# First attention of a three-layer transformer: twelve head pairs in one pipeline, the compressed branch inside it, norms applied at the output projection

## The edit

The 16 causal and 8 banded head passes of the first layer become twelve pairs in the pair pipeline that the later layers use: four banded pairs first, then eight causal ones. Banded heads read at most two key blocks, and their sink is a column of its own in the scores, so maximum and sum include it. Scores use four banks in two pairs where the other pipelines use five, because bank 7 belongs to the compressed branch, whose steps are hung into rounds 1 to 22 as hooks on each engine. The queries of a pair lie in one tile on two halves of the partitions; the staging copies by GpSimd go. Results stay feature-major, so the transposes of the old norm go: gains are applied while splitting into hi and lo, the sums of squares come from one-column matmuls, and the two inverse roots multiply the two halves of the output projection after it. Its first two weight slabs are multiplied in rounds 49 and 54 of the pipeline.

```diff
--- before
+++ after
...
@@ -396,11 +400,12 @@
             w1 = A["cmp_w1"][0, kv]
             sp_group(e, ph["cmp"].g0 + kv,
                      [[(0, cols(w1, 0, 256, slice(4 * s, 4 * s + 4)))] for s in range(4)], 256)
-        gain_load(e, 1, at("cmp_f", 2))
-        gain_load(e, 2)
-        with e.Fori(0, 2) as c:
-            sp_group(e, c + ph["out1"].g0, two_kt(A["w_out"][0], c * W, W))
-        gain_load(e, 3, at("n1_xn", NT))
+        for c in range(2):
+            slabs = two_kt(A["w_out"][0], c * W, W)
+            sp_group(e, ph["out1"].g0 + c, slabs[2:] + slabs[:2])
+            if c == 0:
+                gain_load(e, 2, at("first_x", 12))
+                gain_load(e, 3, at("first_add", 8))
...
+    FIVE_BANKS = ((0, 1), (2, 3), (7, 0), (1, 2), (3, 7))
...
-        def __init__(self, name, soft, pairs, rooms):
+        def __init__(self, name, soft, pairs, rooms, banded=0, ring=FIVE_BANKS, drain=8):
             self.name, self.soft, self.pairs, self.rooms = name, soft, pairs, rooms
+            self.banded, self.ring = banded, ring
             self.steps = 4 * pairs
-            self.rounds = range(self.steps + 8)
+            self.rounds = range(self.steps + drain)
+        def banks(self, g):
+            return self.ring[g % len(self.ring)]
+        def first_key(self, g):
+            return max(0, 2 - g % 4) if g < 4 * self.banded else 0
+        def keys(self, g):
+            return 4 - g % 4 - self.first_key(g)
+        def read(self, g):
+            return self.keys(g) * P + (g < 4 * self.banded)
+        def prob(self, g, x):
+            return band_prob_at(g, x) if g < 4 * self.banded else prob_at(g, x)
+        def scaled_round(self, p):
...
+    first = Pairs("first", 12, 12, first_rooms, 4, FOUR_BANKS, 10)
+    def home(p):
+        return 4 + p if p < 4 else (p - 4) // 2
+    def ends(p):
+        return p < 4 or p % 2 == 1
+    ENDS = [p for p in range(12) if ends(p)]
...
+        def added(p):
+            k = home(p)
+            e.wait_ge(*at("first_x", p + 1))
+            e.wait_ge(*at("cat_fin", k + 1))
+            if p > 4:
+                e.wait_ge(*at("first_add", p - 4))
+            e.tensor_tensor(mixed[:, k, :], mixed[:, k, :], o_sb[:, p % 2, :], ALU.add).then_inc(sem("first_add"), 1)
+        def squared(p):
+            k = home(p)
+            if p < 4:
+                e.wait_ge(*at("first_x", p + 1))
+                dst = swa_sq[:, p, :]
+            else:
+                e.wait_ge(*at("first_add", p - 3))
+                e.wait_ge(*at("first_lo", 4))
+                e.wait_ge(*at("first_ss", 4))
+                dst = mixed[:, 4 + k, :]
+            e.tensor_tensor(dst, mixed[:, k, :], mixed[:, k, :], ALU.mult).then_inc(sem("first_sq"), 1)
+        for r in first.rounds:
+            for p in range(12):
+                if r == 4 * p + 5:
+                    widened(p)
+            if r in slabs:
+                split_slab(e, *slabs[r], SLAB)
+            for p in range(12):
+                if 4 <= p < 11 and r == first.scaled_round(p) + 1:
+                    added(p)
+                if ends(p) and r == first.scaled_round(p) + (1 if p < 4 or p == 11 else 2):
+                    squared(p)
...
+    def first_scores(e, p, i, b):
+        q, v = home(p), p - 4
+        if p < 4:
+            k, k0 = 4 + p // 2, max(0, i - 1)
+        else:
+            k, k0 = 2 * (v % 2) + v // 4, 0
+        n = (i + 1 - k0) * P
+        if p < 4:
+            for x, r in enumerate(HALVES):
+                e.matmul(bank(b[x], 1, n), first_row[r, :], sink[r, 2 * p + x:2 * p + x + 1], start=True, stop=True)
+        for x, r in enumerate(HALVES):
+            e.matmul(bank(b[x], n), qp[r, q, i * P:(i + 1) * P], kk[r, k, k0 * P:(i + 1) * P], start=True, stop=False)
+        if p < 4 and k0 < i:
+            half_masks(e, b, 0, band, band_x, False)
+        return half_masks(e, b, n - P, causal, causal_x)
...
+    def pe_cat(e):
...
+        def scores(half):
+            if half == 0:
+                e.wait_ge(*at("cmp_out", 1))
+            else:
+                e.wait_ge(*at("cat_m", 1))
+            for i in (2 * half, 2 * half + 1):
+                for k in range(4):
+                    m = e.matmul(bank(7, 2 * CMP, i % 2 * 8 * CMP + k * 2 * CMP), qp[:, k, i * P:(i + 1) * P],
+                                 kct[:, k // 2, :, :], start=True, stop=True)
+            m.then_inc(sem("cat_s"), 1)
...
+        def values(k):
+            if k == 0:
+                e.wait_ge(*at("cat_pt", 2))
+            else:
+                e.wait_ge(*at("cat_fin", k))
+            gq, j = k // 2, k % 2
+            e.matmul(bank(7), vbd[:, gq, j * P:(j + 1) * P], cat_t[:, :, gq * P:(gq + 1) * P],
+                     start=True, stop=True).then_inc(sem("cat_o"), 1)
+        def square_sums(j):
+            e.wait_ge(*at("first_sq", j + 1))
+            if j == 0:
+                e.wait_ge(*at("cat_fin", 4))
+            if j == 4:
+                e.wait_ge(*at("first_var", 1))
+            src = swa_sq[:, j, :] if j < 4 else mixed[:, j, :]
+            for t in range(NT):
+                m = e.matmul(bank(7, 1, 4 * (j // 4) + t), src[:, t * P:(t + 1) * P], one[:, 0:1],
+                             start=j % 4 == 0 and t == 0, stop=j % 4 == 3 and t == 3)
+            m.then_inc(sem("first_ss"), 1)
+        hooks = {1: turned_layer, 3: second_layer, 5: lambda: scores(0), 7: lambda: scores(1), 11: lambda: turned(0),
+                 13: lambda: turned(1)}
+        for k in range(4):
+            hooks[15 + 2 * k] = lambda k=k: values(k)
+            hooks[24 + k] = lambda k=k: square_sums(k)
+        for k in range(3):
+            hooks[34 + 8 * k] = lambda k=k: square_sums(4 + k)
+        hooks[57] = lambda: square_sums(7)
+        hooks[49] = lambda: out1_slab(e, 0, 0)
+        hooks[54] = lambda: out1_slab(e, 0, 1)
+        return hooks
+    OUT1_KTS = ((4, 5), (6, 7), (0, 1), (2, 3))
...
+    def out1_free(e, c, s, t):
+        if s == 0 and c == 0 and t == 0:
+            e.wait_ge(*at("first_p", 96))
+        if s == 0 and c == 1:
+            e.wait_ge(*at("out1_scaled", t + 1))
+        if s == 2 and c == 0 and t == 3:
+            e.wait_ge(*at("first_var", 2))
+        if s == 2 and c == 1:
+            e.wait_ge(*at("out1_sum", t + 1))
+    def out1_slab(e, c, s):
+        out1_there(e, c, s)
+        for t in range(NT):
+            out1_free(e, c, s, t)
+            m = out1_tile(e, c, s, t)
+        m.then_inc(slab_used, 1)
...
+    def pe_out1(e, turn_next, when):
+        for c, s in ((0, 2), (0, 3), (1, 0), (1, 1)):
+            out1_slab(e, c, s)
+        for pair in ((0, 1), (2, 3)):
+            for s in (2, 3):
+                if pair[0] == 0:
+                    out1_there(e, 1, s)
+                for t in pair:
+                    out1_free(e, 1, s, t)
+                    m = out1_tile(e, 1, s, t)
+                if pair[0] == 2:
+                    m.then_inc(slab_used, 1)
+                    for t in when.get(s, ()):
+                        turn_next(t)
...
-        e.wait_ge(*at("cmp_ht", 1))
-        for x in range(2):
-            m = e.matmul(bank(3, 62, 0, HD), w2_sb[:, 0, x, :], chid_t[:, 0, x, :], start=x == 0, stop=x == 1)
-        m.then_inc(sem("cmp_kv"), 1)
-        for hd in range(2):
-            for x in range(2):
-                m = e.matmul(bank(hd, HD, 0, NCB), chid_t[:, 1, x, hd * NCB:(hd + 1) * NCB], w2_sb[:, 1, x, :],
-                             start=x == 0, stop=x == 1)
-        m.then_inc(sem("cmp_kv"), 1)
-        e.wait_ge(*at("cmp_out", 1))
...
-        m.then_inc(sem("cat_s"), 1)
-        for i in range(NT):
-            e.wait_ge(*at("cat_p", i // 2 + 1))
-            for x in range(2):
-                m = e.transpose(bank(6 + i // 2, P, (i % 2 * 2 + x) * P), cat_e[:, i, x * P:(x + 1) * P], ident[:, :])
-            if i % 2:
-                m.then_inc(sem("cat_tp"), 1)
-        for i in range(NT):
-            e.wait_ge(*at("cat_pt", 1 if i < 2 else 2))
-            for x in range(2):
...
-        pe_out(e, "out1", "n1_lo", turn("n1"), turn("n3"), {3: (0, 1)})
+            if kv == 0:
+                pe_turn(e, "in1", plan, 4, [at("in1_copy", 20), at("in1_tok", 20)])
+        pe_pair_attend(e, first, first_scores, first_value,
+                       [at("in1_tpa", 9), at("in1_tpd", 9), at("in1_copy", 20), at("first_row", 3)], [], pe_cat(e))
+        pe_out1(e, turn("n3"), {3: (0, 1)})
         pe_up(e, "up1", "n3", turn("n3"))
         pe_down(e, "down1", "up1", turn("n5"), {3: (0, 1)})
...
+        def weights(e, od, i):
+            a = halves[i]
+            e.wait_ge(*at("cat_x", i + 1))
+            e.tensor_tensor(a, a, c_01[:, 2 * i:2 * i + 2, :].unsqueeze(2).broadcast_to(shape), ALU.mult).then_inc(
+                *od.own())
+            e.wait_ge(*od.latest())
+            e.tensor_reduce(sums[i], a, AX.X, ALU.add).then_inc(*od.own())
+            e.wait_ge(*od.latest())
```

(181 more changed lines are left out.)

479 lines of the change are left out of this document (184 added, 295 removed).

## What the kernel has to compute

```python
def hybrid_layer(h, ...):                 # cut to the mixer
    hn = rms_norm(h, attn_pre_norm)
    q_n, k_c, v_c, k_s, v_s, k_w, v_w, g_n, q_w, k_sw, v_sw = split(hn @ w_in)   # q: 8 heads of 64, k and v: 2 heads
    qn = rope(q_n); k_c, k_s, k_w = rope(...)
    ckv = compress([k_c, v_c], cmp_pos, cmp_w1, cmp_w2)     # 31 blocks of 32 tokens, gelu(flat @ w1) @ w2
    o_cmp = compressed_attention(qn, ckv[0], ckv[1], t)     # softmax over the blocks that have ended
    idx = select_blocks(...)                                # top 16 of 8 blocks: all of them
    o_slc = selected_attention(qn, k_s, v_s, idx, t)        # so: causal attention
    o_win = banded_attention(qn, k_w, v_w, 512, None)       # window of 512 on 512 tokens: causal attention
    o_nsa = gates[0] * o_cmp + gates[1] * o_slc + gates[2] * o_win
    o_nsa = rms_norm(o_nsa, nsa_out_norm)                   # over 512 columns
    o_swa = banded_attention(rope(q_w), rope(k_sw), v_sw, 128, swa_sinks)
    o_swa = rms_norm(o_swa, swa_out_norm)                   # over 512 columns
    h = h + rms_norm(concat([o_nsa, o_swa]) @ w_out, attn_post_norm)
    ...                                                     # then the feed-forward block; two more layers follow
```

## Baseline

| | before |
|---|---|
| time, median of 3 runs | 2130.59 us (2127.8 to 2130.89) |
| the profiled execution's own time | 2128.06 us |
| its span | 2126.3 us |
| PE busy | 1966.3 us (92%) |
| PEld (weight load) busy | 1597.5 us (75%) |
| POOL (GpSimd) busy | 1088.3 us (51%) |
| DVE (VectorE) busy | 820.1 us (39%) |
| ACT (ScalarE) busy | 501.2 us (24%) |
| granted TensorE clock, mean | 0.965 |

### Profiler output for the unedited kernel

One profiled execution on the slowest core, in us unless ns is written; L12 is line 12 of the kernel. 1 busy time (PEld: TensorE's weight loads), 2 busy tenths in 40 slices (PEclk: granted clock), 3 DMA queues, 4 the chain that ended last, 5 costly groups with the idle time before them and its releaser, 6 DMA issues.

```text
span 2126.3 us, 29290 instructions
## 1 busy us (share of the span) xinstructions
PE 1966.3 (92%) x10400; PEld 1597.5 (75%) x10400; DVE 820.1 (39%) x1449; ACT 501.2 (24%) x1253; POOL 1088.3 (51%) x704
## 2 busy tenths in 40 slices
PE   5777899689999998999899999999999899999999
PEld 4666577578888887876588888887787578888887
DVE  4763667545343303476542212103452722212100
ACT  2111456422222201345411101001223511111100
POOL 4434001256666665544156666665562555666663
PEclk9887899699999999999999999999999999999999
DMA  4212000122333332212022333332321113233322
GB/s 135 62 59 90 0 0 1 40 90 88 94 96 105 112 95 77 73 52 82 19 80 90 98 99 96 95 97 61 100 81 49 41 50 96 92 98 99 99 91 88
DMA packets 125918, 163.03 MB, mean 77 GB/s; under 512 B 11704, under 2 KB 87432, under 8 KB 125831
## 3 DMA queue, kind: packets, MB, share of 16 engines
q1 hardware_dynamic: 121985, 161.02, 24.4%
q10 hardware_dynamic: 3846, 0.82, 0.2%
HBM read 158.66 MB, written 2.10 MB: 76 GB/s over the span
## 4 chain that ended last, share of the span: by engine, by line
PE 85%; DVE 8%; ACT 3%; issue 2%; POOL 1%; ACTq 1%; DMA 0%; SPq 0%; DVEq 0%; POOLq 0%
PE ps L712 23%; PE ps L714 23%; PE ps L713 23%; PE ps L1153 3%; PE ps L1174 2%; PE ps L1081 2%; PE ps L727 2%; PE ps L845 2%; PE ps L1165 1%; DVE tok L1843 1%; PE ps L1055 1%; PE ps L1271 1%; DVE xt_lo L1853 1%; DVE nmax L2058 1%; DVE rstd L1819 1%
## 5 line engine op out<-in xcount | busy, mean ns | idle before, releaser
L448 POOL TENSOR_TENSOR w_lo<-raw,w_hi 128x1024 fp32r<-128x1024 f32 (+1 forms) x256 | 614.4, 2400 | 21.4
L446 POOL TENSOR_SCALAR w_hi<-raw 128x1024 fp32r<-128x1024 f32 (+1 forms) x256 | 274.6, 1073 | 554.3 <-PE ps L714 529.2
L712 PE MATMUL ps<-xt_hi,w_hi 128*128 128x512 f32 (+1 forms) x1160 | 433.4, 374 | 7.2 <-DVE xt_lo L1853 6.5
L713 PE MATMUL ps<-xt_lo,w_hi 128*128 128x512 f32 (+1 forms) x1160 | 432.7, 373 | 0.0
L714 PE MATMUL ps<-xt_hi,w_lo 128*128 128x512 f32 (+1 forms) x1160 | 432.4, 373 | 0.0
L712 PE MATMUL ps<-w_hi,xt_hi 128*128 128x512 f32 (+3 forms) x672 | 261.9, 390 | 22.9 <-ACT tok L1680 20.0
L713 PE MATMUL ps<-w_lo,xt_hi 128*128 128x512 f32 (+3 forms) x672 | 257.7, 384 | 0.0
L714 PE MATMUL ps<-w_hi,xt_lo 128*128 128x512 f32 (+3 forms) x672 | 257.5, 383 | 0.0
L712 PEld LDWEIGHTS ps<-xt_hi,w_hi 128*128 128x128 f32 x1160 | 219.6, 189 | 47.1 <-DVE xt_lo L1853 7.6
L714 PEld LDWEIGHTS ps<-xt_hi,w_lo 128*128 128x128 f32 x1160 | 219.6, 189 | 38.9
L713 PEld LDWEIGHTS ps<-xt_lo,w_hi 128*128 128x128 f32 x1160 | 219.6, 189 | 38.1
(11 more groups left out here) (315 smaller groups left out, 2428.6 us busy)
## 6 DMA issues: line engine op xcount, KB each, us to landing
raw<-in_w_up SPq DMA_DIRECT2D x88, 256.0 KB
raw<-in_l_w_gate SPq DMA_DIRECT2D x88, 256.0 KB
raw<-in_l_w_up SPq DMA_DIRECT2D x88, 256.0 KB
raw<-in_l_w_down SPq DMA_DIRECT2D x40, 512.0 KB
raw<-in_l_w_in SPq DMA_DIRECT2D x36, 512.0 KB
raw<-in_w_down SPq DMA_DIRECT2D x20, 512.0 KB
raw<-in_l_w_o SPq DMA_DIRECT2D x16, 512.0 KB
raw<-in_w_in SPq DMA_DIRECT2D x12, 512.0 KB
```

Source lines behind the costliest of these rows:

```text
L446: e.tensor_scalar(w_hi[:, s, 0:width], r, 1.0, 0.0, ALU.mult, ALU.add).then_inc(split, 1)
L448: e.tensor_tensor(w_lo[:, s, 0:width], r, w_hi[:, s, 0:width].bitcast(F32), ALU.subtract).then_inc(split, 1)
L712: e.matmul(o, s_hi, m_hi, start=start, stop=False)
L713: e.matmul(o, s_hi, m_lo, start=False, stop=False)
```

## Timing with the edit

Faster: a run takes 3.3% less time than it did.

The change took the kernel from 2129.45 us (2127.8 to 2130.89) to 2058.22 us (2055.51 to 2062.03): the ratio is 0.9667, with a 95% interval of 0.9649 to 0.9685. The profiled execution took 2057.95 us, with a span of 2056.2 us, 70.1 us less than before.

What follows compares the result with a forecast made beforehand. It took the first mixer to be bound by a chain of dependent stages. Causal pairs 78 us, banded with branch 38, 8 of drain and six slabs end the projection near 351, gain 96; less 12 for stalls: 2047 us, 2022 to 2078.

Steps and rivals of the forecast that it cites:

- The chain runs through dependent stages, not through a saturated engine: First mixer, about 195 to 446.7 us: one dependent stage after another sets the time, not a saturated engine.
- Faster, at about 2047 us, range 2022 to 2078: Whole kernel: predicted 2047 us, 2022 to 2078; chance of faster 0.96, within 0.2% 0.02.
- allowance of 12 us for stalls: Taken off the gain: 12 us for hook stalls in in-order engines, lower clock in banded rounds and late output weights.
- Eight causal pairs in 78 us with their drain, priced by the third layer's 76: First layer's causal heads: 78 us in place of 111, as the third layer's eight pairs took 76 with drain.
- Banded pairs in 28 us: Four banded pairs: 38 us at 2.4 us a round, estimated 28 since rounds read at most two key blocks.
- The branch adds 10 us, as VectorE's work in line: Compressed branch inside the banded rounds: 10 us more for its VectorE work, which sits in order there.
- Taking the branch out of its own stretch saves it: Compressed branch, alone from about 195 to 228 us: banded pairs with it take 38 us for the 33 and 52 before.
- Eight microseconds of added drain, partly filled by two slabs of the projection: After the last pair, ending near 311 us: some 8 us of added drain, partly filled by two projection weight slabs.
- Six slabs at 5.3 us: Output projection: the remaining six slabs at some 5.3 us each bring its end to about 351 instead of 446.7.
- Output weights loaded only after the last pair: Output projection: weights loaded only after the last pair were one of the reasons for taking off 12 us.
- The residual and the next norm stay: Behind the output projection: the residual and next norm stay as they were.
- The other way: pairs at 20 us each, ending near 2150: Twelve pairs: hooks stop queues, banded clock is low, some 20 us each instead of 9.5, losing 126; chance of slower 0.02.

## Looking back

### Why the forecast held, and where its sum was off

**The cause of the gain.** The kernel became 71 us faster, 2129.45 to 2058.22 us, chiefly because two heads now go through TensorE side by side. Between a table load behind the compression's gelu and the end of the output projection, which here is the point where the longest chain leaves TensorE, the stretch shrank by 70.0 us, and the shares are: causal heads about 34 us, banded heads 24.7 us, the compressed branch 9.1 us, norm and projection 1.9 us. The shares of the heads are taken without what the branch adds to them, which a kernel without the branch showed (21.2 us in the banded rounds, 3.6 in the causal ones).

**How side by side is seen.** In the old loop PE was busy 110.72 of the 111.12 us of the sixteen causal heads, at a granted clock of 1.00, so nothing but less PE time could shorten it. A score product of one head with 512 keys took 1.12 us there, on 64 of the 128 rows of the array. After the change the four instructions that make the scores of two heads, on rows 0 to 63 and 64 to 127, took 1.13 us together; a causal pair takes 10.25 us on average, with PE busy 8.58, where two heads took 13.9. These two lines are of the timelines, before (two instructions, one head) and after (four instructions, two heads):

```profile
254.15 1.12 PE L1153 MATMUL ps<-kt,q_st 64*128 x2
```

```profile
305.43 1.13 PE L1176 MATMUL ps<-kk,qp 64*128 64x512 f32 x4
```

The Trainium skill, in "TensorE: Matmul & The Clock Gate", section "Why this matters for your kernels", says that small contractions placed in different row groups run at the same time, while one alone takes as long as a full one. The trace agrees with the first half of this: 1.13 us for two, 1.12 us for one. No run here shows the second half.

**The run that tests it.** With scores and values of the causal pairs issued twice, so that PE makes as many score and value products as two heads in turn would need, a pair took 13.30 us on average and the kernel 2087.86 us. 26.5 us of the gain were gone, of the causal heads' 34. VectorE and ScalarE did the same work as in the changed kernel, so their fewer and longer instructions are not what made the causal rounds shorter. With the scores alone twice, PE's busy time rose by 15.9 us and the stretch by 10.2: the waits of PE took the rest. The values on top of that added 16.3 us to both. In the changed kernel most of PE's waits are ended by VectorE's copies out of PSUM; the waits of PE, 243.3 to 323.7 us, by who ended them (total, times, longest):

```profile
PE ps L1104 <- DVE p_turn L2295: 11.0, 12, 2.2
```

Here too the Trainium skill bears: "TensorEngine Tiling (Array Packing)", section "PSUM Bottleneck", says that packing speeds up TensorE but not the emptying of PSUM, and that after a fourfold speedup the copies may become the limit. The 11.0 us point the same way, as PE waited 0.4 us in all in the old loop's causal heads. But VectorE was busy only 56.45 of these 80.40 us, so it was not full, and why its copies came late no run tested. For the banded heads (52.4 to 27.7 us) no run takes the packing away; that it is the same cause is argued from the traces, not shown, and the old loop also ran there at a clock of 0.85.

**Point by point.**

- *The chain runs through dependent stages, not through a saturated engine.* Wrong for the largest share: the causal heads held PE busy 110.72 of 111.12 us. The forecast took its price from the third layer's pairs and did not name the cause, TensorE doing two heads in the time of one.
- *Faster, at about 2047 us, range 2022 to 2078.* Right in direction, and the 2058.22 us lie inside the range; the forecast gain of 83.6 us was 12 too large. Without an allowance of 12 us for stalls the sum put the projection's end at 351; it came at 376.7. Of these 25.7 us the banded rounds with the branch made 10.3, the causal rounds 2.4 and the drain 17.6, and the projection's slabs gave 4.6 back. So the time is inside the range thanks to the allowance and a range of 56 us, in part by luck, and not thanks to the sum.
- *Eight causal pairs in 78 us with their drain, priced by the third layer's 76.* Too small, and the price was misread. The 76 us, from 1626 to 1702 in the old kernel's trace, stop short of the end of that layer's drain: its first projection product comes at 1708.62. Its rounds took 68.4 us and its drain 11.9. By the same points the rounds here took 80.4 us, 76.8 without the branch, and the drain, with no slab in it, 16.1. Why the rounds are longer here no run tested.
- *Banded pairs in 28 us.* Right: 27.7 us with the branch left out.
- *The branch adds 10 us, as VectorE's work in line.* This step failed. It adds 24.7 us, of the 33.9 that it took alone. VectorE's share is 13.7 us, as estimated roughly. The rest comes with PE: its own products for the branch, and a lower clock. PE was busy 40.18 us in the banded rounds with the branch and 23.09 without it. Without the branch the granted clock was 1.00 there; with it 0.76. It fell to the lower level twice, each time where PE had waited for VectorE (busy 0.41 of 2 us from 204 to 206, 0.56 of 4 from 224 to 228), and the two groups of 16 score products of the branch took 2.33 and 3.60 us. How the rest divides between clock and queue order stays open: with short products that nobody reads put into PE's waits the mean clock was 0.82, and the stretch still took 48.75 us, against 48.89.
- *Taking the branch out of its own stretch saves it.* Half wrong: with the branch run ahead of the pairs, by itself and with the same work, the kernel took 2071.99 us and the branch 36.4 us, so hiding it is worth 11.6 us and not the 23 that the sum took.
- *Eight microseconds of added drain, partly filled by two slabs of the projection.* This step failed too, and it is the largest miss of the sum. From the last causal scores to the end of the rounds it took 25.6 us with the two slabs in it, and 16.1 us with the slabs moved behind. So the slabs lengthen the drain by 9.5 us, nearly their own length, and save 10.9 us later; moved out, the projection's end came 2.7 us later, 1.35 of which arose before the drain. One pair's values in the drain took 4.46 us at the lower clock, against 2.3 in the rounds before.
- *Six slabs at 5.3 us.* The price was right, the number ahead of the projection's end was not: PE worked 32.78 us on the six, at a clock of 1.00, so 5.5 each, but the chain left PE after five of them, 27.4 us.
- *Output weights loaded only after the last pair.* This did not hurt: PE was busy 32.78 of these 32.78 us.
- *The residual and the next norm stay.* Right: the projection's end moved by 70.0 us and the span by 70.1.
- *The other way: pairs at 20 us each, ending near 2150.* It did not come: a banded pair with the branch took 12.2 us and a causal one 10.25. Its sum does not add up either, as 126 us over 2047 is 2173.

### What to carry to other kernels

Where PE is busy without a gap and its products use half of the array's rows, ask first whether two of them can go side by side: here that made the causal heads 34 us shorter, and a run that gives PE the products of two heads in turn gave back 26.5. The 25 us of the banded heads probably have the same cause, but no run shows it. A branch moved into another pipeline's rounds isn't free because the engines show idle time there: it cost 24.7 us here, where it cost 36.4 by itself. Price it as its work on the engine that the rounds wait for, plus its work on PE, plus what PE's new waits do to its clock. Price a pipeline's drain by itself, from the last round's scores to the first product of the next stage, and ask what its filling leaves over: two slabs of 5.5 us each in the drain here lengthened it by 9.5 us.

### What the runs showed that was not expected

Two 64-row products in fp32 with 512 columns took 1.13 us side by side and one alone 1.12 us, so the second was free. And filling PE's waits with products that nobody reads moved the low clock without shortening anything: counted from the table load behind the gelu, the ten microseconds from 21.4 on ran at 1.00 instead of 0.75, the next ten at 0.55 instead of 0.59, and the stretch took 48.75 instead of 48.89 us. Issuing the score products twice in every causal pair added 15.9 us to PE's busy time and 10.2 us to the stretch; issuing the values twice as well added 16.3 us to both.
